# Refilling the experts' up matrices by halves of their rows, the down matrix between the halves

## The chip, the cores and the metric

The kernel runs on one core of a Trainium2 chip. Its time is device time in microseconds, the median of several runs. A kernel of this kind is a program with one stream of instructions for each engine: TensorE (PE, matmuls), VectorE (DVE), ScalarE (ACT), GpSimd (POOL) and SyncE (SP), which here does nothing but issue transfers. The streams meet only in semaphores. Transfers between device memory (HBM) and the on-chip memory (SBUF) are done by 16 DMA engines that work through queues: SP's transfers are queue 1 of the profile, GpSimd's indirect ones (gather and scatter by row numbers) are queue 0.

## What is computed

One decoder layer on 512 tokens of width 1024: a mixer (a recurrence and a differential attention), a mixture of experts, an embedding gate, and a last norm. All inputs are float32. This case is about the mixture of experts:

```python
# 64 experts, top 8 of them for each token, expert width 256
for each block of up to 128 tokens of one expert e:
    y = (silu(x @ w1[e]) * (x @ w3[e])) @ w2[e]      # w1, w3: 1024 x 256, w2: 256 x 1024
y_routed = sum over a token's 8 experts of y * weight
```

w1[e] and w3[e] are called the up matrices here, w2[e] the down matrix; each has 1 MB, so an expert costs 3 MB of weights, and 64 experts with two further blocks (for experts with more than 128 tokens) make 66 steps.

## The kernel before

After the mixer and the router (up to about 310 us) the expert loop runs from about 314 to 985 us, then the tail. Steps 0 to 3 and the last six are written out, the others stand in a hardware loop of four turns (`Fori`). A **turn** e of each engine holds work of several steps, so that they overlap:

- GpSimd gathers the token rows of step e+3 (L1754) and scatters the weighted results of step e-1 to `routed` (L1762). An expert's tokens stand in slots 0, 1, 2, ... of 128, one slot to a partition; unused slots have row numbers out of bounds and move nothing.
- TensorE transposes the gathered rows of e+1 (L2079), transposes the hidden of e-1 (L2103), does `up(e)` (L2092 to L2094, 24 matmuls) and `down(e-1)` (L2115 to L2121).
- For precision every float32 product is done in parts: ScalarE makes a rounded high part, VectorE subtracts it from the original and gets the low part, and TensorE multiplies high with high, high with low, and low with high. For the up matrices this is `split_up` on ScalarE (`RU` to `uh`, L931) and `split_up_lo` on VectorE (`RU`, `uh` to `ul`, L1449), each in two halves g = 0, 1: chunks 0 to 3 and 4 to 7 of both matrices' eight chunks (`up_half`). The down matrix is split for one of its two chunks only (`WD` to `LS`, L964, and L1465).
- The order on ScalarE in a turn: high part of the transposed tokens of e+1 (L919), hidden of e-1 (L970, L971), first half of the split of e+1, split of the down matrix of e-1, second half of the split of e+1, sigmoid/silu of e (L955), the two evacuations of the down result of e-1 (L980).
- The order on VectorE: one-hot and indices of later steps, low part of the tokens, first low part of e+1, low part of the down matrix of e-1 (L1465), the product of e (L1456), second low part of e+1.

Raw weights lie in two slots each, by the parity of the step: `RU[:, s]` holds both up matrices, `WD[:, s]` the down matrix. SP refills them. A raw up slot is free when VectorE has made both low parts of its step (semaphore `up_lo`, one count for each half); the down slot is free when TensorE has done the down matmuls (`dn_full`). In turn e SP waits for the low parts of e+1, issues w1 and w3 of e+3 (`refill_up`, L609 to L614), then waits for the down matmuls of e-1 and issues w2 of e+1 (`refill_dn`, L616 to L620). Each matrix goes in one transfer; a partition gets eight chunks of 256 numbers, which lie behind one another in HBM (8 KB). Every slot and matrix has its own semaphore (`up1_in`, `up3_in`, `dn_in`), and ScalarE waits for both up matrices ahead of its first half.

Of the kernel before, what the change touches and what calls it, by code (L numbers as in the profile page):

```python
# [20 lines left out]
KC = D // P  # L21
# [13 lines left out]
F = 256  # L35
# [15 lines left out]
STEPS = NE + 2  # L51
# [22 lines left out]
def build_layer(nc, x, p, positions, ln_mix, w_in, conv_w, conv_b, w_a, b_a, w_i, b_i, rg_lambda,  # L74
# [3 lines left out]
    with ctx:  # L78
        def sb(name, shape, dt=F32):
            return ctx.enter_context(nc.sbuf_tensor(name, shape, dt))  # L80

        def sem(name):
            return ctx.enter_context(nc.semaphore(name))
# [31 lines left out]
        RU = sb("RU", [P, 2, UPW])  # L115
# [27 lines left out]
        def by_matrix(buf):  # L143
            return buf.rearrange("p (w n) -> p w n", w=2)
# [4 lines left out]
        def up_half(buf, g):  # L149
            return by_matrix(buf)[:, :, g * (KC // 2) * F:(g + 1) * (KC // 2) * F]  # L150
# [226 lines left out]
        sh_add = sem("sh_add")  # L377
        xg_zero = sem("xg_zero")
        ws2_in = sem("ws2_in")
        up1_in = [sem(f"up1_in{s}") for s in range(2)]  # L380
        up3_in = [sem(f"up3_in{s}") for s in range(2)]
        dn_in = [sem(f"dn_in{s}") for s in range(2)]
        up_hi = sem("up_hi")
        up_lo = sem("up_lo")
# [111 lines left out]
        def expert_up(e):  # L496
            return (w1[0, bass.ds(e, 1)].rearrange("a (p c) f -> p (a c) f", c=KC),
                    w3[0, bass.ds(e, 1)].rearrange("a (p c) f -> p (a c) f", c=KC))

        def expert_dn(e):  # L500
            return w2[0, bass.ds(e, 1)].rearrange("a (p c) n -> p (a c) n", c=FC)
# [10 lines left out]
        def landed(e, s, extra):  # L512

            if isinstance(e, int):
                return 16 * (e // 2 + 1)
            if not extra:
                return (e - s) * 8 + 16 * (s // 2 + 1)
            return e * 16 + 16 * (1 - STEPS // 2)
# [14 lines left out]
        def _(eng):  # L533
# [43 lines left out]
            eng.dma_start(gain_p[:, :], ln_ple[0].rearrange("(p c) -> p c", c=KC)).then_inc(gain_p_in, 16)  # L577


            def load_up(e, s):  # L580
                for w, (src, landed_up) in enumerate(zip(expert_up(e), (up1_in, up3_in))):
                    eng.dma_start(by_matrix(RU[:, s, :])[:, w, :].rearrange("p (c f) -> p c f", c=KC), src).then_inc(landed_up[s], 16)

            def load_dn(e, s):
                eng.dma_start(wdn[s], expert_dn(e)).then_inc(dn_in[s], 16)
# [13 lines left out]
            for t in range(2):  # L599
                store_row(t)  # L600
            eng.wait_ge(mix_full, NT * HALVES)
            load_up(0, 0)
            for t in range(2, NT):
                store_row(t)
            load_up(1, 1)
            eng.wait_ge(sh_dn, NT * HALVES)
            load_dn(1, 1)

            def refill_up(e, s, step):  # L609
                src = expert_up(e)  # L610
                split = 2 * (step - 1) if isinstance(step, int) else eng.snap((step - 1) * 2)
                eng.wait_ge(up_lo, split)
                for w, landed_up in enumerate((up1_in, up3_in)):
                    eng.dma_start(by_matrix(RU[:, s, :])[:, w, :].rearrange("p (c f) -> p c f", c=KC), src[w]).then_inc(landed_up[s], 16)  # L614

            def refill_dn(e, s, step):  # L616
                src = expert_dn(e)
                dn_read = (step - 1) * HALVES if isinstance(step, int) else eng.snap((step - 1) * HALVES)
                eng.wait_ge(dn_full, dn_read)
                eng.dma_start(wdn[s], src).then_inc(dn_in[s], 16)  # L620

            refill_up(2, 0, 2)
            refill_up(3, 1, 3)
            for e in range(1, U):
                refill_up(e + 3, (e + 3) % 2, e + 3)
                refill_dn(e + 1, (e + 1) % 2, e + 1)
            with eng.Fori(1, NE // U - 1) as i:
                for s in range(U):
                    e_up = eng.snap(i * U + (s + 3))
                    e_dn = eng.snap(i * U + (s + 1))  # L630
                    refill_up(e_up, (s + 3) % 2, e_up)
                    refill_dn(e_dn, (s + 1) % 2, e_dn)

            eng.wait_ge(routes, 1)
            expert_of = list(range(NE)) + [eng.value_load(xtab[0:1, 0, j:j + 1], min_val=0, max_val=NE - 1) for j in range(2)]
# [3 lines left out]
            def load_gate(half):  # L639
                eng.dma_start(wpg[half], w_ple_gate[0].rearrange("(p c) n -> p c n", c=KC)[:, 4 * half:4 * half + 4, :]).then_inc(wpg_in[half], 16)  # L640

            for e in range(NE - U, STEPS - 1):
                if e + 3 < STEPS:
                    refill_up(expert_of[e + 3], (e + 3) % 2, e + 3)
                if e == STEPS - 2:
                    eng.wait_ge(up_lo, 2 * (STEPS - 1))
                    load_gate(0)
                refill_dn(expert_of[e + 1], (e + 1) % 2, e + 1)
            eng.wait_ge(up_full, STEPS - 1)
            load_gate(1)  # L650
            pairs = eng.value_load(xnum[0:1, 0:1], min_val=0, max_val=MAXX // 2)
            with eng.If(pairs > 1):
                with eng.Fori(1, pairs) as i:
                    for j in range(2):
                        e = eng.value_load(xtab[0:1, 0, bass.ds(i * 2 + j, 1)], min_val=0, max_val=NE - 1)
                        step = eng.snap(i * 2 + (NE + j))
                        up_src, dn_src = expert_up(e), expert_dn(e)
                        split = eng.snap(step * 2)
                        dn_read = eng.snap(step * HALVES)
                        eng.wait_ge(up_lo, split)  # L660
                        for w, landed_up in enumerate((up1_in, up3_in)):
                            eng.dma_start(by_matrix(RU[:, 1, :])[:, w, :].rearrange("p (c f) -> p c f", c=KC),
                                          up_src[w]).then_inc(landed_up[1], 16)
                        eng.wait_ge(dn_full, dn_read)
                        eng.dma_start(wdn[1], dn_src).then_inc(dn_in[1], 16)
            with eng.Else():
# [6 lines left out]
            for n in range(NT * PAIRS):  # L673
                t, g = divmod(n, PAIRS)
# [12 lines left out]
        def _(eng):  # L687
# [150 lines left out]
            for k in range(NSLOT + 1):  # L838
# [24 lines left out]
                if 1 <= k <= RC:  # L863
                    c = k - 1
# [56 lines left out]

            def split_up(e, s, extra=False, lower=None):
                w = 1 if extra else s % 2
                eng.wait_ge(up1_in[w], landed(e, s, extra))
                eng.wait_ge(up3_in[w], landed(e, s, extra))
                if extra:
                    eng.wait_ge(up_full, e)
                elif not isinstance(e, int) or e >= 2:
                    eng.wait_ge(up_full, e - 1)
                for g in range(2):  # L930
                    act.activation(up_half(uh[w][:, :], g), up_half(RU[:, w, :], g), ACT.Copy).then_inc(up_hi, 1)  # L931
                    if g == 0 and lower:
                        lower()

            for t in range(NT + 1):
                if t < NT:
                    eng.wait_ge(sh_up, t + 1)
                    if t >= 2:
                        eng.wait_ge(sh_h, t - 1)
                    act.activation(sgb[:, t % 2, :], PS[:, SH_BANK[t], 0:F], ACT.Sigmoid).then_inc(sh_sig, 1)  # L940
                if t:
                    eng.wait_ge(sh_T, t)

                    act.activation(hT[:, 0:FC, (t - 1) * P:t * P], PS[:, SHT_BANK[t - 1], 0:F].rearrange("p (c n) -> p c n", n=P),
                                   ACT.Copy).then_inc(sh_hT, 1)
                if t == 2:
                    eng.wait_ge(mix_full, NT * HALVES)
                    split_up(0, 0)
# [37 lines left out]
            def turn(e, s, first=False, last=False):  # L986
                if not last:
                    tx(e + 1, (s + 1) % U)
                if not first:
                    hidden_evac(e - 1, (s - 1) % U)  # L990
                if last:
                    split_dn(e - 1, (s - 1) % U)
                    eng.wait_ge(gain_p_in, 16)
                    eng.wait_ge(up_full, STEPS - 1)
                    for c in range(4):
                        gate_hi_part(c)
                if not last:
                    if first:
                        eng.wait_ge(sh_dn, NT * HALVES)
                    split_up(e + 1, (s + 1) % U, lower=None if first else lambda: split_dn(e - 1, (s - 1) % U))  # L1000
                sig(e, s)
                if not first:
                    down_evac(e - 1, (s - 1) % U)
# [1255 lines left out]
```

## Time and profile before

| | us |
|---|---|
| median of 3 runs (lowest, highest) | 1072.31 (1071.15, 1074.74) |
| the profiled execution | 1068.97 |
| its span, first to last instruction | 1067.4 |

| engine | busy us | share of the span |
|---|---|---|
| PE (matmuls) | 996.9 | 93% |
| DVE | 830.9 | 78% |
| ACT | 686.6 | 64% |
| POOL | 153.5 | 14% |

All rows of a profile come from one execution, so sums are made against 1068.97 us. A busy share is an average over stages. TensorE's matmuls overlap, and the profile models their ends, so a busy PE isn't PE at its peak: whether it was held up shows in the length of a turn. The releaser behind an arrow is the event that ended a wait; "issue" there means that the profile shows none.

### The profile page before, as it was taken

The page shows a single profiled execution, that of the slowest core. Times are in us where ns is not written, and L with a number is a line of the kernel's source. Part 1 is how long each engine was busy: PE and PEld are TensorE (multiplying, and loading weights), DVE is VectorE, ACT ScalarE, POOL GpSimd, SP SyncE. Part 2 cuts the span into 40 slices and gives each one's busy share as a digit, 9 for nine tenths or more (in the row PEclk, how much of TensorE's full clock was granted, in tenths as well). Part 3 has the DMA queues.
Part 4 walks back from the last instruction along what each step waited for, and adds up shares of the span by engine and source line. Part 5 has one row for each costly group of instructions (what it writes and reads, how often), then busy time and mean ns, then how long its engine had stood idle before and what let it go on. Part 6 is the DMA issues. An engine that isn't in the chain of part 4 may idle for free.

```text
span 1067.4 us, 15388 instructions
## 1 busy us (share of the span) xinstructions
PE 996.9 (93%) x4634; PEld 750.4 (70%) x4635; DVE 830.9 (78%) x1376; ACT 686.6 (64%) x1011; POOL 153.5 (14%) x159
## 2 busy tenths in 40 slices
PE   5999786989988999999999999999999999988896
PEld 4887465877446777777777777777777777766475
DVE  6636889543868788888888888888888888876896
ACT  5323887312136777777777777877877877766546
POOL 1001110000011121221221221221221212211000
PEclk9999999789999999999999999999999999999999
DMA  6422011415037999999998989988998999997871
GB/s 197 165 80 79 22 58 40 197 39 211 7 139 290 352 359 373 378 367 372 381 356 356 364 350 358 362 349 352 344 352 351 347 360 373 391 388 300 348 304 79
DMA packets 69522, 290.61 MB, mean 272 GB/s; under 512 B 22384, under 2 KB 22896, under 8 KB 43376
## 3 DMA queue, kind: packets, MB, share of 16 engines
q1 hardware_dynamic: 50192, 255.54, 62.2%
q0 software_dynamic: 19008, 33.60, 8.3%
q10 hardware_dynamic: 288, 1.05, 0.4%
q8 instruction: 18, 0.29, 0.1%
q14 instruction: 16, 0.13, 0.0%
HBM read 286.97 MB, written 38.80 MB: 305 GB/s over the span
## 4 chain that ended last, share of the span: by engine, by line
PE 36%; DMA 28%; DVE 19%; ACT 9%; issue 5%; SPq 2%; DVEq 0%; ACTq 0%; POOLq 0%
DMA WD<-in_w_dram 24%; DVE ul L1449 6%; ACT uh L931 4%; PE PS L1834 4%; PE PS L1836 4%; PE PS L1835 4%; PE PS L2115 3%; DMA RU<-in_w_dram 3%; PE PS L2094 3%; PE PS L2092 3%; PE PS L2093 3%; SPq L614 2%; PE PS L2188 1%; PE PS L2079 1%; DVE mx L1258 1%
## 5 line engine op out<-in xcount | busy, mean ns | idle before, releaser
L1449 DVE TENSOR_TENSOR ul<-RU,uh 128x2048 fp32r<-128x2048 f32 x132 | 302.0, 2288 | 70.4 <-ACT uh L931 70.4
L931 ACT ACTIVATE uh<-RU 128x2048 fp32r<-128x2048 f32 x132 | 253.6, 1923 | 8.1 <-issue 7.6
L2092 PE MATMUL PS<-ul,xgh 128*128 128x512 f32 x528 | 212.4, 402 | 0.0
L2094 PE MATMUL PS<-uh,xgl 128*128 128x512 f32 x528 | 206.6, 391 | 0.0
L2093 PE MATMUL PS<-uh,xgh 128*128 128x512 f32 x528 | 205.3, 389 | 0.0
L980 ACT ACTIVATE WK<-PS,wgt 128x512 f32<-128x512 f32 x132 | 90.9, 688 | 112.9 <-PE PS L2121 112.9
L1762 POOL DMA_INDIRECT routed<-WK,ixd x66 | 66.8, 1012 | 512.0 <-ACT WK L980 287.7
L2115 PE MATMUL PS<-WD,WK 128*128 128x512 f32 x264 | 134.8, 592 | 3.8 <-issue 1.9
L2094 PEld LDWEIGHTS PS<-uh,xgl 128*128 128x128 f32 x528 | 99.1, 188 | 22.1
L2093 PEld LDWEIGHTS PS<-uh,xgh 128*128 128x128 f32 x528 | 99.4, 188 | 19.2
L2092 PEld LDWEIGHTS PS<-ul,xgh 128*128 128x128 f32 x528 | 99.9, 189 | 18.2
L964 ACT ACTIVATE LS<-WD 128x1024 fp32r<-128x1024 f32 x66 | 70.3, 1066 | 39.6 <-DMA WD<-in_w_dram 39.3
L2119 PE MATMUL PS<-TS,LS 128*128 128x512 f32 x132 | 87.2, 661 | 7.3 <-DVE TS L1465 6.8
L1442 DVE TENSOR_TENSOR xgl<-PS,xgh 128x512 fp32r<-128x512 f32 x132 | 84.8, 685 | 2.2 <-ACT xgh L919 2.2
L1465 DVE TENSOR_TENSOR TS<-WD,LS 128x1024 fp32r<-128x1024 f32 x66 | 80.6, 1221 | 5.8 <-ACT LS L964 5.3
L1754 POOL DMA_INDIRECT WK<-hf_rows,ixg x66 | 68.7, 1040 | 90.6 <-issue 60.3
L2079 PEld LDWEIGHTS PS<-ident,WK 128*128 128x128 f32 x528 | 69.0, 191 | 8.7 <-DVE h L1399 1.6
L919 ACT ACTIVATE xgh<-PS 128x512 fp32r<-128x512 f32 x132 | 71.3, 596 | 5.4 <-PE PS L2079 5.4
L2079 PE MATMUL PS<-ident,WK 128*128 128x128 f32 x528 | 69.6, 275 | 1.3 <-DVE h L1399 0.8
L2119 PEld LDWEIGHTS PS<-TS,LS 128*128 128x128 f32 x132 | 24.7, 187 | 63.5 <-DVE TS L1465 47.4
L2115 PEld LDWEIGHTS PS<-WD,WK 128*128 128x128 f32 x264 | 49.4, 188 | 15.4 <-issue 2.3
L1834 PE MATMUL PS<-wl,ah 128*128 128x512 f32 x136 | 55.5, 408 | 2.4 <-DVE wl L1124 2.2
(293 smaller groups left out, 1625.8 us busy)
## 6 DMA issues: line engine op xcount, KB each, us to landing
RU<-in_w_dram SPq DMA_DIRECT2D x132, 1024.0 KB, 8.4
WD<-in_w_dram SPq DMA_DIRECT2D x66, 1024.0 KB, 12.9
TL<-routed SPq DMA_DIRECT2D x16, 1024.0 KB, 12.8
wraw<-in_w_in_dram SPq DMA_DIRECT2D x20, 512.0 KB, 5.5
wraw<-in_w_out_dram SPq DMA_DIRECT2D x8, 512.0 KB, 3.3
TL<-in_w_ple_gate_dram SPq DMA_DIRECT2D x2, 2048.0 KB, 10.9
h<-in_x_dram SPq DMA_DIRECT2D x4, 512.0 KB, 7.6
swu<-in_ws_dram SPq DMA_DIRECT2D x2, 1024.0 KB, 7.1
```

Of the source, the lines that this page charges most:

```text
L931: act.activation(up_half(uh[w][:, :], g), up_half(RU[:, w, :], g), ACT.Copy).then_inc(up_hi, 1)
L980: act.activation(yb[:, s % 2, n * BANK:(n + 1) * BANK], PS[:, 6 + n, :], ACT.Copy, scale=wgt[:, s:s + 1]).then_inc(half_out, 1)
L1442: v.tensor_tensor(xgl[:, s % 2, 4 * j:4 * j + 4, :], PS[:, 2 + j, :].rearrange("p (c n) -> p c n", n=P), xgh[:, s % 2, 4 * j:4 * j + 4, :] ...
L1449: v.tensor_tensor(up_half(ul[w][:, :], g), up_half(RU[:, w, :], g), up_half(uh[w][:, :], g), ALU.subtract).then_inc(up_lo, 1)
L1465: v.tensor_tensor(dn_first_lo[w], wdn[w][:, 0, :], dn_first_hi[w], ALU.subtract).then_inc(dn_lo, 1)
L1834: pe.matmul(PS[:, bank, :], ahi, blo, start=(q == 0 and n == 0), stop=False)
L2079: mm = pe.transpose(PS[:, 2 + j, c * P:(c + 1) * P], xg[:, s % 2, :].rearrange("p (q c) -> p c q", c=KC)[:, 4 * j + c, :], ident[:, :])
L2092: pe.matmul(up_bank(s % 2), xh, up_cols(ul[w][:, :], c), start=(c == 0), stop=False)
L2093: pe.matmul(up_bank(s % 2), xh, up_cols(uh[w][:, :], c), start=False, stop=False)
L2094: mm = pe.matmul(up_bank(s % 2), xl, up_cols(uh[w][:, :], c), start=False, stop=(c == KC - 1))
L2115: pe.matmul(PS[:, 6 + n, :], hTe[:, s % 2, 1, :], wdn[w][:, 1, cols_], start=True, stop=False)
L2119: pe.matmul(PS[:, 6 + n, :], hid_hi[s % 2], dn_first_lo[w][:, cols_], start=False, stop=False)
```

## The change

`load_up_half` loads chunks 4g to 4g+3 of both up matrices, a transfer for each matrix, 4 KB a partition. `refill_up` gets a half g and waits for that half's low part only: for the low parts of step e+1's half 0, `up_lo` at 2(e+1)+1, and for half 1, at 2(e+1)+2 (`step` in the code is e+3). In each turn SP now issues: half 0 of both up matrices, the down matrix, half 1 of both up matrices. The semaphores `up1_in` and `up3_in` (by matrix) become `up_in[g]` (by half, two transfers for each count), and ScalarE waits for each half ahead of that half's split.

```diff
+            def load_up_half(src, s, g):
+                rows_ = KC // 2
+                for w in range(2):
+                    eng.dma_start(by_matrix(RU[:, s, :])[:, w, g * rows_ * F:(g + 1) * rows_ * F].rearrange("p (c f) -> p c f", c=rows_),
+                                  src[w][:, g * rows_:(g + 1) * rows_, :]).then_inc(up_in[g][s], 16)
...
-            def refill_up(e, s, step):
+            def refill_up(e, s, step, g):
                 src = expert_up(e)
-                split = 2 * (step - 1) if isinstance(step, int) else eng.snap((step - 1) * 2)
+                split = 2 * (step - 1) + g - 1 if isinstance(step, int) else eng.snap(step * 2 + (g - 3))
                 eng.wait_ge(up_lo, split)
-                for w, landed_up in enumerate((up1_in, up3_in)):
-                    eng.dma_start(by_matrix(RU[:, s, :])[:, w, :].rearrange("p (c f) -> p c f", c=KC), src[w]).then_inc(landed_up[s], 16)
+                load_up_half(src, s, g)
...
-            refill_up(2, 0, 2)
-            refill_up(3, 1, 3)
+            for e in range(2, 4):
+                for g in range(2):
+                    refill_up(e, e % 2, e, g)
             for e in range(1, U):
-                refill_up(e + 3, (e + 3) % 2, e + 3)
+                refill_up(e + 3, (e + 3) % 2, e + 3, 0)
                 refill_dn(e + 1, (e + 1) % 2, e + 1)
+                refill_up(e + 3, (e + 3) % 2, e + 3, 1)
             with eng.Fori(1, NE // U - 1) as i:
                 for s in range(U):
                     e_up = eng.snap(i * U + (s + 3))
                     e_dn = eng.snap(i * U + (s + 1))
-                    refill_up(e_up, (s + 3) % 2, e_up)
+                    refill_up(e_up, (s + 3) % 2, e_up, 0)
                     refill_dn(e_dn, (s + 1) % 2, e_dn)
+                    refill_up(e_up, (s + 3) % 2, e_up, 1)
...
             for e in range(NE - U, STEPS - 1):
                 if e + 3 < STEPS:
-                    refill_up(expert_of[e + 3], (e + 3) % 2, e + 3)
+                    refill_up(expert_of[e + 3], (e + 3) % 2, e + 3, 0)
                 if e == STEPS - 2:
                     eng.wait_ge(up_lo, 2 * (STEPS - 1))
                     load_gate(0)
                 refill_dn(expert_of[e + 1], (e + 1) % 2, e + 1)
+                if e + 3 < STEPS:
+                    refill_up(expert_of[e + 3], (e + 3) % 2, e + 3, 1)
...
             def split_up(e, s, extra=False, lower=None):
                 w = 1 if extra else s % 2
-                eng.wait_ge(up1_in[w], landed(e, s, extra))
-                eng.wait_ge(up3_in[w], landed(e, s, extra))
                 if extra:
                     eng.wait_ge(up_full, e)
                 elif not isinstance(e, int) or e >= 2:
                     eng.wait_ge(up_full, e - 1)
                 for g in range(2):
+                    eng.wait_ge(up_in[g][w], landed(e, s, extra) * 2)
                     act.activation(up_half(uh[w][:, :], g), up_half(RU[:, w, :], g), ACT.Copy).then_inc(up_hi, 1)
```

The first two experts' up matrices (`load_up`) are loaded in the same halves.

## Rows read from the trace of the kernel before

**Rows 1.** The page: the chain by line, and queue 0 (packets, MB, share)

```profile
DMA WD<-in_w_dram 24%; DVE ul L1449 6%; ACT uh L931 4%; PE PS L1834 4%; PE PS L1836 4%; PE PS L1835 4%; PE PS L2115 3%; DMA RU<-in_w_dram 3%; PE PS L2094 3%; PE PS L2092 3%; PE PS L2093 3%; SPq L614 2%; PE PS L2188 1%; PE PS L2079 1%; DVE mx L1258 1%
...
q0 software_dynamic: 19008, 33.60, 8.3%
```

**Rows 2.** Windows, three turns: us, busy PE PEld DVE ACT POOL, clock, DMA share, GB/s

```profile
606.59:616.51 9.92, 9.92 (x50) 7.65 (x50) 8.56 (x13) 7.62 (x11) 2.02 (x2) 1.00 0.90 351
...
626.43:636.84 10.41, 10.20 (x51) 7.62 (x50) 8.54 (x13) 7.74 (x11) 2.03 (x2) 1.00 0.91 366
...
939.01:952.37 13.36, 10.22 (x46) 7.35 (x46) 7.78 (x10) 7.52 (x11) 2.02 (x2) 1.00 0.98 407
```

**Rows 3.** Timeline of SP: start, us, the issue of refills of up matrices

```profile
353.59 0.81 SPq L614 DMA_DIRECT2D RU<-in_w_dram  x2
...
615.81 0.81 SPq L614 DMA_DIRECT2D RU<-in_w_dram  x2
...
907.88 0.81 SPq L614 DMA_DIRECT2D RU<-in_w_dram  x2
```

**Rows 4.** The chain that ended last, in order of time: start, us, what

```profile
606.80 13.42 DMA WD<-in_w_dram
```

**Rows 5.** Timeline of ACT, then of DVE, turn from 606.59

```profile
605.56 0.69 ACT L980 ACTIVATE WK<-PS,wgt 128x512 f32<-128x512 f32 x1 [0.88 <-PE PS L2121]
...
607.41 1.95 ACT L931 ACTIVATE uh<-RU 128x2048 fp32r<-128x2048 f32 x1
609.85 1.06 ACT L964 ACTIVATE LS<-WD 128x1024 fp32r<-128x1024 f32 x1 [0.49 <-DMA WD<-in_w_dram]
610.82 1.90 ACT L931 ACTIVATE uh<-RU 128x2048 fp32r<-128x2048 f32 x1
612.62 0.36 ACT L955 ACTIVATE WK<-PS 128x256 f32<-128x256 f32 x1
...
609.39 2.29 DVE L1449 TENSOR_TENSOR ul<-RU,uh 128x2048 fp32r<-128x2048 f32 x1 [1.14 <-ACT uh L931]
611.60 1.22 DVE L1465 TENSOR_TENSOR TS<-WD,LS 128x1024 fp32r<-128x1024 f32 x1
...
613.35 2.29 DVE L1449 TENSOR_TENSOR ul<-RU,uh 128x2048 fp32r<-128x2048 f32 x1
```

**Rows 6.** Landing of the up transfer issued at 616.2; of all at L614

```profile
DMA to landing us min/median/max: 11.5/11.5/11.5
...
DMA to landing us min/median/max: 4.7/8.7/14.2
```

**Rows 7.** Timeline of all engines, turn from 626.43: the late splits and matmul

```profile
627.80 1.92 ACT L931 ACTIVATE uh<-RU 128x2048 fp32r<-128x2048 f32 x1 [0.40 <-issue]
...
630.56 1.06 ACT L964 ACTIVATE LS<-WD 128x1024 fp32r<-128x1024 f32 x1 [0.84 <-DMA WD<-in_w_dram]
...
633.23 0.50 PE L2119 MATMUL PS<-TS,LS 128*128 128x512 f32 x1 [0.21 <-DVE TS L1465]
```

**Rows 8.** Windows as in rows 2: the loop's middle, and two microseconds of it

```profile
345.00:918.00 573.00, 568.31 (x2730) 434.89 (x2730) 483.99 (x680) 435.90 (x570) 115.81 (x113) 1.00 0.93 360
...
616.00:618.00 2.00, 2.00 (x16) 1.73 (x16) 1.97 (x6) 2.00 (x6) 0.96 (x1) 1.00 0.71 231
```

**Rows 9.** Windows as in rows 2, the start of the loop

```profile
323.00:326.00 3.00, 3.00 (x14) 2.44 (x14) 3.00 (x8) 2.67 (x3) 0.00 (x0) 1.00 0.23 42
331.90:334.40 2.50, 2.50 (x21) 2.27 (x20) 2.22 (x8) 1.90 (x6) 0.33 (x1) 1.00 0.40 70
```

**Rows 10.** Queues (packets, MB, share) at 603 to 606, 1000 to 1010, 345 to 918

```profile
q1 hardware_dynamic: 139, 1.00, 78.9%
q0 software_dynamic: 135, 0.26, 22.5%
...
q1 hardware_dynamic: 1051, 4.04, 102.6%
...
q1 hardware_dynamic: 24479, 178.31, 80.0%
```

More of the change, by code:

```diff
@@ L379, in build_layer @@
         ws2_in = sem("ws2_in")
-        up1_in = [sem(f"up1_in{s}") for s in range(2)]
-        up3_in = [sem(f"up3_in{s}") for s in range(2)]
+        up_in = [[sem(f"up_in{g}{s}") for s in range(2)] for g in range(2)]
         dn_in = [sem(f"dn_in{s}") for s in range(2)]
@@ L577, in _ @@
             eng.dma_start(gain_p[:, :], ln_ple[0].rearrange("(p c) -> p c", c=KC)).then_inc(gain_p_in, 16)
+            def load_up_half(src, s, g):
[3 more added lines that the diff above has]
+                                  src[w][:, g * rows_:(g + 1) * rows_, :]).then_inc(up_in[g][s], 16)
             def load_up(e, s):
-                for w, (src, landed_up) in enumerate(zip(expert_up(e), (up1_in, up3_in))):
-                    eng.dma_start(by_matrix(RU[:, s, :])[:, w, :].rearrange("p (c f) -> p c f", c=KC), src).then_inc(landed_up[s], 16)
+                for g in range(2):
+                    load_up_half(expert_up(e), s, g)
             def load_dn(e, s):
@@ L620, in refill_dn @@
                 eng.dma_start(wdn[s], src).then_inc(dn_in[s], 16)
-            refill_up(2, 0, 2)
-            refill_up(3, 1, 3)
+            for e in range(2, 4):
+                for g in range(2):
+                    refill_up(e, e % 2, e, g)
             for e in range(1, U):
-                refill_up(e + 3, (e + 3) % 2, e + 3)
+                refill_up(e + 3, (e + 3) % 2, e + 3, 0)
                 refill_dn(e + 1, (e + 1) % 2, e + 1)
+                refill_up(e + 3, (e + 3) % 2, e + 3, 1)
             with eng.Fori(1, NE // U - 1) as i:
@@ L660, in _ @@
                         eng.wait_ge(up_lo, split)
-                        for w, landed_up in enumerate((up1_in, up3_in)):
-                            eng.dma_start(by_matrix(RU[:, 1, :])[:, w, :].rearrange("p (c f) -> p c f", c=KC),
-                                          up_src[w]).then_inc(landed_up[1], 16)
+                        for g in range(2):
+                            load_up_half(up_src, 1, g)
                         eng.wait_ge(dn_full, dn_read)
```

## The prediction

> **What bounds the kernel now.** I read the page first. By the share of busy time nothing but TensorE looks like a bound, yet the chain of waits puts 24% of the span on the arrival of the down matrices (WD), more than on any instruction [rows 1]. So the question is what a turn of the expert loop waits for, and that is read turn by turn. A turn that nothing holds up takes 9.92 us, measured from one expert's first up matmul to the next one's; others take 10.41 us or, once, 13.36 us [rows 2]. The first 9.92 us have TensorE busy throughout at the full clock, so 9.92 us is its floor. Between the refill issued at 353.59 and that at 907.88 lie 55 turns [rows 3]: 554.29 / 55 = 10.08 us each. Against 55 x 9.92 = 545.6 that leaves 8.7 us of stalls, and the turn of 13.36 us adds 3.4. About 12 us is therefore all that better timed transfers can ever win in the loop.
>
> What the stalls are: the down matrix issued at 606.80 arrives 13.42 us later, at 620.22 [rows 4], which is 4.4 us after the next refill has been issued at 615.81 [rows 3]. ScalarE splits it when it comes, as it does the one of the turn before at 609.85 [rows 5]. The second up matrix of that next refill, issued at 616.2, takes 11.5 us [rows 6], so it is there at 627.7, and the first split of that expert starts at 627.80 after 0.40 us of idling; it should have started 0.82 us after the turn's begin (607.41 less 606.59), at 627.25. The DVE chain behind it is late by the same half microsecond, and the matmul that needs the low part of the down matrix waits at 633.23 [rows 7]: that is the turn of 10.41 us. Both kinds of arrival are thus just in time or just late, the up matrices with a need at +0.8 us of the turn and the down matrix with a need at about +3.9 (its split must end by 611.60, when the low part starts, and takes 1.06).
>
> Whether the transfers are late because they are issued late or because the DMA engines are full decides this case. Over the loop their share is 0.93, but just behind the refill it falls to 0.71 [rows 8]. In that very stretch the down matrix issued at 606.80 is still arriving. So some of the 16 engines have run dry while the slowest still have 4 us of work left from the last refill. What differs between engines: queue 0 moved 33.60 MB in 132 gathers and scatters [rows 1], 0.2545 MB or 62 rows of 4 KB each; the slots of an expert fill from partition 0, so I take it (an estimate, the trace doesn't name an engine) that the engines of the lower partitions carry nearly all of these rows and the others almost none. The slow group never runs out of work between refills; its work per turn is the period, 10.08 us, just over TensorE's 9.92.
>
> **The change, part by part.** Each turn had three transfers of 1 MB: up, up, down. Now it has five: two of 0.5 MB (rows 0 to 3 of both up matrices) as soon as the first low part is done, then the down matrix, then the other two halves.
>
> Issue times. The first low part ends at 609.39 + 2.29 = 611.68, the second at 615.64 [rows 5], so the first halves are issued 3.96 us sooner. The down matrix no longer stands behind the second low part and two issues of 0.4 us; it waits for the down matmuls alone, whose last result is there when ScalarE takes it at 605.56 [rows 5]; so it goes out near 605.5 and not at 606.80, 1.3 us sooner. The second halves go out near 606.0, where both whole matrices go now. SP issues two transfers more a turn, 2 x 0.4 us of a queue that is idle otherwise; nothing is lost there. If the down matmuls are late, the second halves now wait behind them; they have a turn and a half until they are needed.
>
> Deadlines. Arrival order was up, up, down, with needs at +0.8, +0.8 and +3.9. It becomes first halves (+0.8), down (+3.9), second halves. These are needed when the second split starts, 610.82, +4.2; but that split may slip: behind it come the sigmoid at 612.62 and DVE's product and second low part at 613.35, and DVE idles 1.14 us before its next first low part [rows 5]. So +5.3 in all. The last byte of the 3 MB had to be there at +3.9; now it may come at +5.3. That is a gain of 1.4 us, **once**: a full group of engines that may lag 1.4 us more is still full. The other two deadlines get over 2 us of room each.
>
> The start. At 323 to 326 us the DMA share is 0.23 and at 331.9 to 334.4 it is 0.40 [rows 9]: before the loop fills up, the engines stand dry for 3.0 x 0.77 + 2.5 x 0.60 = 3.8 us because the next refill waits for the second low part. Issued 3.96 us sooner, the halves cover most of that; a 1 MB half lasts some 2.5 us, so some holes stay. I take 3.0 us of lead, once (ends 1.5 and 3.8). It reaches the end only because the loop is bound by these engines.
>
> The descriptors. A partition's piece of an up matrix is 8 KB in a row; a half is 4 KB. So 2 MB a turn go in 512 packets, not 256, and 32 more of a few bytes for the two added semaphores' updates. What a packet costs by itself, from a stretch with both sizes [rows 10]: 3 us x 16 engines = 48 engine-us; queue 1 took 37.9 for 139 packets and 1.00 MB, queue 0 took 10.8 for 135 packets and 0.26 MB. With a cost per packet and one per MB, these two give 9.6 ns a packet and 36.6 us a MB; as the shares add up to 101.4%, packets overlap by about 2.5 ns, which leaves 7 ns. 256 x 7 ns / 16 = 0.11 us a turn on every engine. Bounds: the late stretch in which queue 1 moves 4 KB rows alone costs 1.026 x 160 / 4.04 = 40.6 engine-us a MB. Against 37.9 that is (2.7 x 2.1) / 16 = +0.35 us a turn; against the average of the whole loop, 0.800 x 573 x 16 / 178.31 = 41.1, it is -0.07. I take +0.11, the value of the loop itself, and keep -0.07 to +0.35. For 62 refills: **+6.8 us** (ends -4 and +22).
>
> Here a page speaks against the change: the Trainium skill, "DMA: Bandwidth & Descriptors", "Rules for kernel authors", wants at least 1 MiB in a transfer, and its section "Bandwidth" has 2.0 us of fixed cost in each; a rival below says what that would be in this kernel.
>
> Other edits. ScalarE waited for both matrices ahead of its two splits; now it waits twice, ahead of each. The first wait is met sooner; the second stands behind the split of the down matrix, so behind it queue the second split, the sigmoid and the evacuations; its price is in the deadline of +5.3. The waits for up_full are unchanged. After the loop the two loads for the gate keep their place.
>
> Sum: +6.8 - 3.0 - 1.4 = +2.4 us, on the profiled execution's 1068.97 (span 1067.4 and 1.6 around it): 1071.4. The median of the runs, 1072.31, is 3.3 above the profiled one; so the median to expect is 1072.31 + 2.4 = **1074.7 us**.
>
> **The rivals.**
> 1. *The engines are not full, the issue was late.* Then the stalls go: 8.7 us, and up to 3.4 in the turn of 13.36. For it: the share is 0.93 on average [rows 8], and most turns run at TensorE's floor already. Against it: the last arrival always comes some 4 us after the next issue. The halves in 4 KB pieces could also be the cheaper ones (-0.07). Minus 6 to 12 us: about 1063 us (1061 to 1067).
> 2. *The small packets decide.* The slow engines are full, and a 4 KB packet costs what the late stretch shows. From the point where the price per turn is over 4.4 / 62 = 0.07 us the kernel loses; at 0.11 to 0.35 and with the lead used up it is (0.11 to 0.35) x 62 less 1.5 to 4.4: for the middle, 0.2, 12.4 - 4 = +8 us, 1080.
> 3. *The late second halves hold ScalarE.* If its tolerance is 0 and not 1.1 us, the gain of 1.4 shrinks to 0.3: +3.5, still in reach of the forecast, 1076.
> 4. *Each transfer pays a fixed time.* The soonest that an up matrix lands after its issue is 4.7 us, the median 8.7 [rows 6]; of the 4.7 the 1 MB itself is about 2.4 (37.9 / 16), so 2.3 us are latency. Were it paid per transfer in a full queue, two more a turn would be 2 x 2.3 x 62 = 285 us: 1357. Against it: the second up matrix of a refill is there at 627.7 [rows 6] and the down matrix behind it by 630.56 [rows 7], 2.9 us apart, rows of queue 0 included, so the latency lies beside the transfers ahead. That is also what the Trainium skill's rule would give if its 2.0 us were serial ("DMA: Bandwidth & Descriptors", "Latency and other measured facts", has most of it as a round trip); the trace disagrees while the queue is full.
>
> **How the numbers follow.** A measurement of this kernel can tell about 0.3%, 3.2 us. Forecast (no change that can be told, -3 to +3): 0.37, rival 3 inside it. Rival 1: 0.31. Rival 2: 0.31. Rival 4: 0.01. The range reaches from most of rival 1 to the middle and more of rival 2: 1064 to 1082. Faster 0.31, same 0.37, slower 0.32.
>
> **What would show it.** Right: issues of the up halves 4 us apart with the down matrix between them; no ScalarE idling ahead of a first split; a DMA share over the loop of 0.94 or more; turns still of 10.0 to 10.2 us, held by the second halves' arrival at ScalarE's second split, in the later part of the loop above all, while the first 15 to 20 turns run at 9.92; dry spells at the start gone; packets up by some 18 thousand, and queue 1's engine time per MB up by 1 to 2% in the loop. Wrong: all turns at 9.92 (the engines were never the bound), or a time per MB that is no higher.

## The result, and the profile after

The changed kernel takes 1087.37 us (median of 4 runs, 1080.45 to 1089.63) beside 1073.53 us for the kernel before (4 runs, 1071.15 to 1076.55): a ratio of 1.0117, 95% interval 1.0063 to 1.0170. That is slower by about 1.2%, clear of the noise, and above the predicted range of 1064 to 1082. A ratio is estimated here from the runs in the chip's faster state alone, so it need not equal the quotient of the two medians. The profiled execution took 1087.54 us, its span is 1085.8.

The page of the changed kernel, parts 1, 3 (queue, packets, MB, share of 16 engines), 4 (the chain by line), 5 (instructions: count, busy, mean, idle before and its releaser) and 6 (issues, KB each, us to landing). Lines below the changed loader have moved by 7 (L931 is now L938):

```profile
DMA packets 88531, 290.62 MB, mean 268 GB/s; under 512 B 24496, under 2 KB 25008, under 8 KB 79280
...
q1 hardware_dynamic: 69200, 255.54, 65.7%
...
DMA RU<-in_w_dram 12%; PE PS L2122 6%; PE PS L2099 5%; PE PS L2101 5%; PE PS L2100 5%; PE PS L1841 4%; DVE ul L1456 4%; DMA routed<-WK,ixd 4%; PE PS L1843 4%; PE PS L1842 4%; PE PS L2086 3%; PE PS L2126 2%; DMA TL<-routed 2%; PE PS L2128 2%; PE PS L2127 2%
...
L938 ACT ACTIVATE uh<-RU 128x2048 fp32r<-128x2048 f32 x132 | 254.7, 1931 | 112.7 <-DMA RU<-in_w_dram 112.4
...
L1463 DVE TENSOR_TENSOR WK<-WK,PS 128x256 f32<-128x256 f32 x66 | 27.8, 420 | 96.4 <-ACT WK L962 96.1
...
RU<-in_w_dram SPq DMA_DIRECT2D x264, 512.0 KB, 8.1
WD<-in_w_dram SPq DMA_DIRECT2D x66, 1024.0 KB, 14.3
```

The 24% of the chain that the down matrices had [rows 1] is gone; the up matrices have 12% in its place. ScalarE now idles 112 us ahead of its splits for them, and DVE idles 96 us ahead of the product that stands behind them.

Turns of the changed loop in windows (stretch: us, busy PE PEld DVE ACT POOL with counts, clock, DMA share, GB/s). First the two stretches of [rows 9], then an early turn, a late one, the last long one, and the middle of the loop, as in [rows 8]:

```profile
323.00:326.00 3.00, 2.77 (x13) 2.34 (x14) 3.00 (x5) 2.23 (x4) 0.00 (x0) 1.00 0.95 341
331.90:334.40 2.50, 2.50 (x15) 1.83 (x15) 2.50 (x4) 1.38 (x3) 0.00 (x0) 1.00 0.90 331
...
385.60:395.52 9.92, 9.92 (x50) 7.66 (x50) 8.46 (x12) 7.62 (x11) 2.03 (x2) 1.00 1.01 376
...
570.28:581.54 11.26, 10.19 (x51) 7.62 (x50) 9.87 (x13) 8.36 (x12) 2.53 (x2) 1.00 0.95 350
...
955.38:968.98 13.60, 10.51 (x47) 7.44 (x46) 6.17 (x12) 6.89 (x10) 2.03 (x2) 1.00 1.01 383
...
345.00:918.00 573.00, 558.84 (x2675) 425.12 (x2675) 464.95 (x667) 421.81 (x556) 128.66 (x112) 1.00 0.98 351
```

The dry spells at the start are gone (0.95 and 0.90, where they were 0.23 and 0.40). Over the loop the engines are busier, 0.98 after 0.93, and move less, 351 GB/s after 360. More engine time goes into each byte; not all of it costs time, as e4 and e5 below show.

What a slow turn looks like: ACT, then DVE and PE, in the turn from 570.28 (start, us, instruction, idle before and its releaser):

```profile
571.82 1.96 ACT L938 ACTIVATE uh<-RU 128x2048 fp32r<-128x2048 f32 x1
574.38 1.06 ACT L971 ACTIVATE LS<-WD 128x1024 fp32r<-128x1024 f32 x1 [0.61 <-DMA WD<-in_w_dram]
577.05 1.91 ACT L938 ACTIVATE uh<-RU 128x2048 fp32r<-128x2048 f32 x1 [1.61 <-DMA RU<-in_w_dram]
578.87 0.36 ACT L962 ACTIVATE WK<-PS 128x256 f32<-128x256 f32 x1
...
579.27 0.42 DVE L1463 TENSOR_TENSOR WK<-WK,PS 128x256 f32<-128x256 f32 x1 [1.39 <-ACT WK L962]
...
577.94 0.50 PE L2126 MATMUL PS<-TS,LS 128*128 128x512 f32 x1 [1.07 <-DVE TS L1472]
```

The second halves reach ScalarE at +6.8 us of the turn (577.05 less 570.28); the prediction's deadline for them was +5.3. Behind the split stand the sigmoid (L962), DVE's product and, through it, TensorE.

Where the 18.4 us between the two spans lie, worked out from the starts of each turn's first up matmul, where turn 0 begins with step 0's: turns 4 to 14 take 9.92 us each (10.14 before), together 2.4 us less; turns 15 to 59 take 10.42 (10.05 before), 45 x 0.37 = 16.7 us more; turns 60 to 62, with the loads for the gate, 1.2 more. The other 2.9 lie ahead of these turns and behind them.

### The profile page after: what moved, and what is told of

Same layout as the page of the kernel before. It is cut to its first block, busy times and chain, and to the rows that moved or that the text cites. A ratio compares the mean times of both kernels' runs of the same rounds, so it can differ in the third digit from the quotient of the medians.

```text
span 1085.8 us, 15722 instructions
## 1 busy us (share of the span) xinstructions
PE 1002.4 (92%) x4634; PEld 750.8 (69%) x4635; DVE 823.8 (76%) x1376; ACT 682.3 (63%) x1011; POOL 168.0 (15%) x159
## 4 chain that ended last, share of the span: by engine, by line
PE 48%; DVE 19%; DMA 19%; issue 8%; ACT 4%; SPq 1%; DVEq 0%; ACTq 0%; POOLq 0%
DMA RU<-in_w_dram 12%; PE PS L2122 6%; PE PS L2099 5%; PE PS L2101 5%; PE PS L2100 5%; PE PS L1841 4%; DVE ul L1456 4%; DMA routed<-WK,ixd 4%; PE PS L1843 4%; PE PS L1842 4%; PE PS L2086 3%; PE PS L2126 2%; DMA TL<-routed 2%; PE PS L2128 2%; PE PS L2127 2%
## 5 line engine op out<-in xcount | busy, mean ns | idle before, releaser
L938 ACT ACTIVATE uh<-RU 128x2048 fp32r<-128x2048 f32 x132 | 254.7, 1931 | 112.7 <-DMA RU<-in_w_dram 112.4
L1769 POOL DMA_INDIRECT routed<-WK,ixd x66 | 82.8, 1254 | 492.2 <-ACT WK L987 401.4
L987 ACT ACTIVATE WK<-PS,wgt 128x512 f32<-128x512 f32 x132 | 88.5, 686 | 55.3 <-PE PS L2128 54.6
L2126 PE MATMUL PS<-TS,LS 128*128 128x512 f32 x132 | 87.3, 662 | 18.4 <-DVE TS L1472 18.0
L1463 DVE TENSOR_TENSOR WK<-WK,PS 128x256 f32<-128x256 f32 x66 | 27.8, 420 | 96.4 <-ACT WK L962 96.1
L971 ACT ACTIVATE LS<-WD 128x1024 fp32r<-128x1024 f32 x66 | 70.9, 1074 | 13.1 <-DMA WD<-in_w_dram 12.7
```

The lines of the kernel that those rows point to most:

```text
L987: act.activation(yb[:, s % 2, n * BANK:(n + 1) * BANK], PS[:, 6 + n, :], ACT.Copy, scale=wgt[:, s:s + 1]).then_inc(half_out, 1)
L1769: g.indirect_dma_start(routed, bass.IndirectOffsetOnAxis(ap=ixd[:, s:s + 1], axis=0), yb[:, s % 2, :], None, bounds_check=CHOICES - 1, oob ...
L2126: pe.matmul(PS[:, 6 + n, :], hid_hi[s % 2], dn_first_lo[w][:, cols_], start=False, stop=False)
```

## The experiments

The median of the kernel before that belongs to a run stands in brackets; a run without one shares that of the run ahead of it. "Turns" are turns 15 to 59 unless others are named; engine time per MB is the share of queue 1 between 345 and 918 us x 573 x 16 over its MB, 41.1 before and 44.9 after, where queue 1 has

```profile
q1 hardware_dynamic: 39827, 174.34, 85.4%
```

**Only the size of the pieces (e1), only the five transfers (e2), only the number of transfers (e3).** In the kernel before, with its time and order of issue:

```diff
 e1: each up matrix still one transfer, but in 256 pieces of 4 KB
-  eng.dma_start(by_matrix(RU[:, s, :])[:, w, :]..., src[w])
+  eng.dma_start(raw_matrix(RU[:, s, :], w), src[w].rearrange("p (g c) f -> p g (c f)", g=2))
 e2: the changed kernel's half rows, all four at the old time, the down matrix last
-  refill_up(e_up, ..., 0); refill_dn(...); refill_up(e_up, ..., 1)
+  refill_up(e_up, ..., 0); refill_up(e_up, ..., 1); refill_dn(...)
 e3: each up matrix in two transfers of 64 partitions, pieces of 8 KB
+  for q in range(2):
+    eng.dma_start(by_matrix(RU[:, s, :])[q * 64:q * 64 + 64, w, :]..., src[w][q * 64:q * 64 + 64])
```

> The kernel before with one thing changed: the raw slot of the up matrices keeps the two halves of a matrix 4 KB apart, so each 1 MB transfer goes in 256 pieces of 4 KB in place of 128 of 8 KB; number, order and time of the transfers stay, and every row is still read whole. Theory P (the piece is what costs: each piece risks the same stretch, in the changed kernel 24 ns on average over the 159 ns of a 4 KB packet, in the kernel before 27 over 309): turns of about 10.3 us, ratio 1.012 to 1.025, packets of 4 KB at a mean near 183 ns. Theory S (half rows read at a stride of 8 KB are what costs): ratio 1.00 to 1.006, mean near 168 ns. Theory T (more transfers, or issues in mid-turn, cost): ratio 1.00 to 1.006.

Measured: 1085.14 us (1072.72), ratio 1.0099 (1.0064 to 1.0134), turns of 10.30 us. The turns are theory P's; the ratio lies between the ranges of the theories, nearest to P's.

> The changed kernel with its five transfers (four half-row transfers of 0.5 MB and the down matrix), but all issued where the kernel before issues: both halves after the second low part, the down matrix last. Theories P and S: as slow as the changed kernel or slower, since the lead and the later deadline are gone too, ratio 1.012 to 1.025. Theory T in its form that the moment of the issues costs: ratio 1.00 to 1.006; in its form that the number of transfers costs: 1.01 or more.

Measured: 1086.82 us, 1.0102 (1.0069 to 1.0134), a little under the 1.012 to 1.025 of P and S, and within T's form by number, which e3 was to test. Small pieces at the old time and in the old order give nearly the whole loss.

> The kernel before with each up matrix in two transfers of 64 partitions each, pieces of 8 KB, at the old time and in the old order: five transfers a turn, packets as before. Theories P and S: ratio 0.997 to 1.004, turns of 10.07 us. Theory T (the number of transfers costs): 1.01 or more.

Measured: 1477.77 us, 1.3715 (1.3627 to 1.3804). Theory T's "1.01 or more" takes this in, but it names no mechanism of this size. It was made to test the number of transfers, and it is the largest effect of all. Its window of the middle of the loop:

```profile
345.00:918.00 573.00, 428.48 (x1621) 289.79 (x1622) 293.26 (x409) 260.85 (x339) 68.56 (x68) 0.82 0.94 216
```

and its queue 1 in the same stretch (packets, MB, share):

```profile
q1 hardware_dynamic: 15601, 105.83, 80.8%
```

At a share of 0.94 the engines move 216 GB/s, for 360 before: 70.0 us of engine time per MB, and the median 8 KB packet of queue 1, the down matrices' included, took 589 ns (309 before). The clock granted here is 0.82 on average, with TensorE waiting a quarter of the time. As a test of the number of transfers e3 says nothing, since the shape of the transfer changed too.

**The order alone, with large pieces (e4).** The two parts of a split are the two matrices, not two halves of the rows: w1 goes after the first low part, then the down matrix, then w3. Three transfers, 8 KB pieces. Each part now holds all rows of one matrix, so TensorE waits for both low parts ahead of its first up matmul.

```diff
-  return by_matrix(buf)[:, :, g * (KC // 2) * F:(g + 1) * (KC // 2) * F]
+  return by_matrix(buf)[:, g, :]
...
+  eng.dma_start(by_matrix(RU[:, s, :])[:, g, :]..., src[g]).then_inc(up_in[g][s], 16)
```

> The changed kernel's order in time with whole 8 KB pieces: the two halves of a split are the two matrices in place of the two sets of rows, so w1 of step e+3 is issued after the first low part, then the down matrix, then w3 after the second: three transfers of 1 MB a turn. TensorE waits for both low parts before its first up matmul (the second ends 0.9 us before it in the kernel before). Theories P and S: only the lead and the later deadline are left of the change, so the time is that of the kernel before less up to 4 us, ratio 0.988 to 1.00. Theory T (issues in mid-turn cost): 1.01 or more. If TensorE's wait for the second low part bites (w3 arrives late), turns show it ahead of the up matmuls.

Measured: 1071.49 us, 0.9982 (0.9959 to 1.0006). Turns 4 to 14 take 9.92 us, turns 15 to 59 10.08; 25 turns in a row run at 9.92 before the first late one (the changed kernel has 12). TensorE's later start costs 2.3 us once: turns 0 to 3 take 42.97 us together, 40.72 before. Its window, with 11 GB/s more than the changed kernel, and below it the longest waits for an up matrix in it and in the changed kernel (us in total, times, longest):

```profile
345.00:918.00 573.00, 568.50 (x2738) 438.16 (x2739) 482.21 (x683) 433.73 (x570) 121.10 (x114) 1.00 0.97 362
```

```profile
ACT uh L935 <- DMA RU<-in_w_dram: 46.1, 34, 3.0
```

```profile
ACT uh L938 <- DMA RU<-in_w_dram: 98.8, 52, 3.2
```

The order gives a lead once, as the prediction had it (the whole kernel can't be told from before), and the time that the changed kernel loses is not in its order.

**Are the engines of the low partitions full (e5, e6, e9)?** The slots of an expert fill from 0, so its 62 gathered and scattered rows lie in the low partitions. Here the slots are numbered so that they spread over all partitions, in the changed kernel (e5), in the kernel before (e6) and in e4 (e9):

```diff
-  g.iota(slots[:, :, :], [[P, MAXB + 1], [1, P]], base=0, ...)
+  for b in range(MAXB + 1):
+    for h_ in range(2):
+      g.iota(slots[:, b, h_ * HALF:(h_ + 1) * HALF].rearrange("p (a e r) -> p a e r", a=2, e=8),
+             [[64, 2], [2, 8], [16, 4]], base=b * P + h_, ...)
```

> The changed kernel with one thing added: the slots of an expert's tokens lie over the partitions in another order (slot 0, 1, 2, ... on 16 different groups of partitions in turn), so that the rows gathered and scattered fall evenly on all 16 DMA engines and not on half of them. Theory G (the price of the change is paid by a full group of engines that carries the rows): that group's load falls by some 5 rows each way, 5 x 2 x 0.156 = 0.8 us a turn or so on each of its engines, under the 9.92 us of TensorE; turns of 9.92 to 10.0 us, ratio 0.988 to 0.998, that is 15 to 20 us under the changed kernel. Rival (the price is paid on the waits of ScalarE, by latency or order, not by a full group): 1.005 to 1.015 as the changed kernel.

Measured: 1058.96 us (1073.16), 0.9871 (0.9824 to 0.9919). Its window of the middle of the loop:

```profile
345.00:918.00 573.00, 573.00 (x2773) 442.67 (x2770) 492.43 (x693) 440.41 (x578) 119.07 (x116) 1.00 1.00 366
```

All 56 turns from 4 to 59 take 9.92 us; the ratio is a little better than theory G's 0.988 to 0.998. Nothing of the transfers' bytes, sizes or order differs from the changed kernel; only where the 62 rows lie.

> The kernel before with the same spread of the slots, nothing else. Theory G: the 8.7 us of stalls in the loop go, and part of the 3.4 in the turn with the extra loads: ratio 0.988 to 0.993. Rival (arrivals are late by latency): 0.997 to 1.003.

Measured: 1064.97 us, 0.9921 (0.9899 to 0.9942).

> The by-matrix kernel (whole 8 KB pieces, w1 of step e+3 after the first low part, then the down matrix, then w3) with the even spread of the slots over the DMA engines. With no engine full, TensorE's 9.92 us a turn bound every turn, as with the changed kernel and even slots: ratio 0.984 to 0.990, 1056 to 1061 us. If the three larger transfers leave the turn with the extra loads (wpp, p) late, that one turn costs 2 to 6 us more: 0.990 to 0.993.

Measured: 1062.75 us (1075.69), 0.9887 (0.9840 to 0.9933). So with the rows spread the change turns from a loss of 1.2% into a gain: 1058.96 against 1064.97 without it, 6.0 us. In the profiled executions it lies in turn 62, in which the loads for the gate come in between: 16.16 us in e6, 9.73 in e5 and in e9.

**What a piece costs (e7, e8, e10, e11).** e7 assigns the features to the transposes so that a half of an up matrix is 512 KB in one run of memory; pieces, transfers, time and order are the changed kernel's. e11 is e7 issued at the old time with the down matrix last, e8 has pieces of 2 KB in e1's form, e10 is e4 reading 8 KB of every 16 KB over two experts, so that it multiplies by other weights than the layer's.

```diff
 e7
-  w1[0, bass.ds(e, 1)].rearrange("a (p c) f -> p (a c) f", c=KC)
+  w1[0, bass.ds(e, 1)].rearrange("a (g p c) f -> g p (a c) f", g=2, c=KC // 2)
-  xg[:, s % 2, :].rearrange("p (q c) -> p c q", c=KC)[:, 4 * j + c, :]
+  xg[:, s % 2, :].rearrange("p (g q c) -> p g c q", g=2, c=4)[:, j, c, :]
 e10
+  m[0, bass.ds(e, 2)].rearrange("a (p c) f -> (a p) c f", c=2 * KC)[:, 0:KC, :]
```

> The changed kernel with another assignment of the 1024 features to partitions and chunks, so that half a matrix is one contiguous 512 KB in HBM (4 KB a partition, partitions 4 KB apart) where the changed kernel reads 4 KB of every 8. Piece size, number, order and time of the transfers stay. Theory P (pieces cost): as the changed kernel, 1.007 to 1.016. Theory S (the stride costs): 0.996 to 1.004.

Measured: 1074.67 us (1073.16), 1.0002 (0.9977 to 1.0027), turns of 10.19 us. Nearly all of the loss is gone although there are as many 4 KB pieces as in the changed kernel. The window of e7, for 0.98 and 351 GB/s of the changed kernel:

```profile
345.00:918.00 573.00, 567.61 (x2711) 437.96 (x2712) 474.94 (x678) 429.96 (x566) 127.54 (x114) 1.00 0.97 358
```

and its queue 1 in that stretch, 43.4 us of engine time per MB (0.840 x 573 x 16 / 177.43):

```profile
q1 hardware_dynamic: 40542, 177.43, 84.0%
```

> The kernel before with the up matrices in pieces of 2 KB (four a partition and matrix, whole matrices, three transfers a turn, old time and order). In 4 KB pieces this was 1.0099: 256 more pieces a turn. Theory P, in proportion to the pieces (768 more): 1.03, range 1.022 to 1.04. If only a full group's margin counts and not the pieces: under 1.02.

Measured: 1095.28 us, 1.0215 (1.0163 to 1.0266), turns of 10.37, just under P's range and above the other's. 768 added pieces cost 2.2%, 256 cost 1.0%: growing, but not in proportion. Both kernels also have e1's form, on which see e12.

> The by-matrix kernel (ratio 0.998, turns of 10.05 us) in which the up transfers read other bytes: 8 KB of every 16 KB over two neighbouring experts' matrices, so the results are not the layer's. Number, size, pieces, targets and times of the transfers stay. Theory S as a matter of HBM (half of every stretch skipped costs, whatever the piece): turns longer by 0.2 us or more, ratio 1.01 or more. If it is only 4 KB pieces at 8 KB that cost: ratio 0.996 to 1.003.

Measured: 1071.41 us (1075.69), 0.9964 (0.9940 to 0.9988), turns of 10.07, as e4. Gaps in what is read cost nothing at 8 KB pieces.

> The halves at the old time and in the old order (1.0102 with 4 KB read of every 8) with each half contiguous in HBM. Theory S: most of the price goes, ratio 1.000 to 1.005, the rest being 0.11 us a turn for the pieces. If at the old time the price is one of pieces or of the number of transfers: 1.008 or more.

Measured: 1071.56 us, 0.9965 (0.9940 to 0.9989), turns of 10.00. That is below the 1.000 to 1.005 expected. The same five transfers with the same waits and half rows (e2) stood at 1.0102. So the half rows, with 4 KB read and 4 KB left out in turn, are what costs there, as in the changed kernel against e7: two pairs that differ in the addresses read (and in the features' order) alone. That five transfers for three cost nothing e11 doesn't show by itself, since its ScalarE waits for the first halves only ahead of its first split, where the kernel before waits for both whole matrices.

**Why does e1 cost 1.0% and e11 nothing (e12, e13)?** e12 is e11 with one transfer for each up matrix, of two runs of 4 KB pieces, and ScalarE waits for both matrices ahead of its first split. e13 is e12 with the slots spread.

```diff
-  eng.dma_start(by_matrix(RU[:, s, :])[:, w, g * rows_ * F:(g + 1) * rows_ * F]..., src[w][g])
+  eng.dma_start(by_matrix(RU[:, s, :])[:, w, :].rearrange("p (g n) -> p g n", g=2), src[w])
...
-  eng.wait_ge(up_in[g][w], landed(e, s, extra) * 2)
+  if g == 0:
+      for m in range(2):
+          eng.wait_ge(up_in[m][w], landed(e, s, extra))
```

> As e11_contiguous_old_time (features split so that each half of a matrix is one contiguous 512 KB, issued at the old time), but with one transfer of 1 MB per up matrix, its 256 pieces of 4 KB written by one two-level pattern, as in e1_pieces_4kb; three transfers a refill instead of five. e1 cost 1.0% and e11 nothing, with 4 KB packets that last the same (179 ns). Theory A: the two-level form is the cost (SP takes 0.56 us for such an issue instead of 0.38, and the first packet of a refill that is issued just in time comes 0.4 us later): about 1.010 of before (1.006 to 1.014), turns 15 to 59 of 10.25 to 10.35 us. Theory B: the order of addresses is the cost (e1 reads the two 4 KB pieces of a partition one behind the other, rows of 8 KB pitch across partitions; e11 reads each half straight through): then this kernel is like e11, 0.997 to 1.000, turns of 10.0 us.

Measured: 1084.70 us (1074.47), 1.0097 (1.0069 to 1.0125), turns of 10.35. e1 and e12 share two things that e11 has not: the two-level transfer, and a first split that waits for the whole refill. Issues and queues between 345 and 918 us, of e12:

```profile
q1 hardware_dynamic: 38144, 174.21, 80.6%
...
RU<-in_w_dram SPq DMA_DIRECT2D x110, 1024.0 KB, 9.6
WD<-in_w_dram SPq DMA_DIRECT2D x55, 1024.0 KB, 13.6
```

and of e11:

```profile
q1 hardware_dynamic: 41001, 179.15, 82.2%
...
RU<-in_w_dram SPq DMA_DIRECT2D x228, 512.0 KB, 6.8
WD<-in_w_dram SPq DMA_DIRECT2D x57, 1024.0 KB, 11.9
```

Per MB the two take the same, 42.4 and 42.1 us, and in e12 the down matrix still arrives 1.7 us later. The price is not in the packets' engine time. Nor is it SP's time: an up transfer takes SP 0.56 us in e1 and 0.41 in e12 (0.38 before, medians). That part of e12's theory A falls. The waits between 345 and 918 us (us in total, times, longest) show where e12 loses its time:

```profile
ACT uh L937 <- DMA RU<-in_w_dram: 17.2, 28, 1.3
```

e1 has 20.7 us of waits ahead of its first splits (28 times), the kernel before 3.9 (8 times), e11 none. In turns 15 to 59 the last up transfer lands later than 0.76 us into the turn, where an unhindered first split starts, in 28 turns of e12 (16.9 us late in all) and in 23 turns of e11 (9.1 us in all): e11's ScalarE is then at work on the first halves. So, as an estimate from these landings, about 9 of the 17 us are the price of waiting for the whole refill, and at most the rest that of the transfer's form. A kernel with e11's transfers and e12's wait was not run, and the run with even slots cannot part the two either.

> As e12_contiguous_one_transfer (each up matrix one transfer of 256 pieces of 4 KB, issued at the old time, 1.0% slower than before) with the slots of an expert spread evenly over the DMA engines as in e5. Theory A: the two-level transfers lose their 0.3 us a turn only because a group of engines is full with gathered and scattered rows, so spreading the rows hides them as it hid the half rows: 0.987 to 0.993 of before, turns 4 to 59 of 9.92 to 9.97 us. Theory B: such a transfer itself starts or ends later, however the rows are spread, and the refill at the old time is then just too late: turns of 10.15 us or more, 1.000 of before or above.

Measured: 1067.47 us (1072.59), 0.9964 (0.9942 to 0.9986), turns of 10.01. This missed A's 0.987 to 0.993. I had forgotten that a turn with e7's features has a floor of its own, 9.98 and not 9.92 us (e14 below), 0.06 x 62 = 3.7 us or 0.35%. Less that, it is within 0.1% of e6: the price is gone once the group isn't full, and first splits wait for 1.6 us in all, not 17.2. Whether the form of a transfer delays a full group at all stays open.

**The fastest version (e5), with contiguous halves on top (e14).**

> The changed kernel with contiguous halves (e7, 1.0002 of before) and slots spread evenly (e5, 0.9871 of before, half rows of 4 KB in every 8). Theory A: with even slots the bytes of the half rows are hidden under TensorE in every turn, so contiguous halves add nothing: 0.986 to 0.990 of before, as e5. Theory B: the share of 1.00 in e5 says that the engines are nearly full again, and cheaper halves (13 us cheaper between after and e7) still show at the loop's ends: 0.980 to 0.985.

Measured: 1062.21 us, 0.9894 (0.9852 to 0.9937); all turns of 9.98 us. Cheaper halves add nothing where TensorE is the bound, and the features' order costs 0.06 us a turn. Of all that ran, e5 is the fastest: the change plus spread slots, 1.3% below before.

## Why the prediction was wrong

**What bounds the loop: right, and now shown.** A floor of 9.92 us a turn, a group of DMA engines filled by the gathered rows while others run dry: I had called it an estimate. e5, e6 and e9 move only those rows, and every turn from 4 to 59 is at 9.92 (e6: 53 of 56). No trace names an engine, so the group is seen only in this effect. Rival 1, engines not full, falls.

**Issue times, order and start: right; the lead was shorter.** SP's timeline in an early turn:

```profile
384.56 0.33 SPq L624 DMA_DIRECT2D WD<-in_w_dram  x1
385.15 6.52 SPq L582 DMA_DIRECT2D RU<-in_w_dram  x4
...
394.49 0.33 SPq L624 DMA_DIRECT2D WD<-in_w_dram  x1
395.06 6.52 SPq L582 DMA_DIRECT2D RU<-in_w_dram  x4
```

The down matrix goes out 1.04 us ahead of the turn from 385.60, 1.1 forecast. The second halves follow at 385.15, and the first halves of the refill after it end the group, going out by 391.67; their second halves follow at 395.06, with the down matrix at 394.49 between them, so that a refill's halves lie 4.2 us apart, 3.96 forecast. The start's gain, (0.95 - 0.23) x 3.0 + (0.90 - 0.40) x 2.5 = 3.4 us, lies within the 1.5 to 3.8 given. The lead lasts 12 turns, 15 to 20 forecast: the price used it up sooner.

**The deadlines: right in kind.** Between 345 and 918 us ScalarE waits for only 5 first splits, 1.9 us of its 98.8 (none was forecast), and the second halves hold it, as said. The 112 us of the profile's page look like rival 3, but that was a deadline of +4.2 in place of +5.3, worth 1.1 us once. Late halves are where a full group's shortfall shows; e5 keeps this order of waits and has none of it.

**The price of the transfers: this is the step that failed.** Taken: +0.11 us a turn, 256 pieces x 7 ns over 16 engines, with bounds of -0.07 to +0.35. Measured: 10.42 against e4's 10.08, the same order with large pieces, is +0.34, and against before +0.37, over the upper bound. The windows put it at (44.9 - 42.9) us per MB x 3.15 MB / 16 = 0.39. It has two parts.
- The pieces as such: e7 against e4, 10.19 - 10.08 = 0.11 us, the value taken. It takes in the two added transfers as well, and 0.06 of it is e7's higher floor in the turns that nothing holds up, so this part may be less.
- The half rows: the changed kernel against e7, 10.42 - 10.19 = 0.23 us, or 12.7 us of time. No row of before showed a transfer that skips every other 4 KB. I priced the change as "more packets of 4 KB" from rows in which the 4 KB packets lay side by side [rows 10], and never asked whether the addresses read were the same.

I had forecast queue 1's time per MB at 1 to 2% more; it is 9% more (41.1 to 44.9). Part of that costs no time: e4 has 42.9 at no cost, perhaps because transfers issued earlier have more beside them, which no run tests. So the forecast of this view missed, too, and the view alone would have overstated the price.

**The sum.** With +0.37 in place of +0.11, 62 turns make +22.9 - 3.0 - 1.4 = +18.5 us; the profiled difference is 18.6. The agreement is closer than its parts deserve, since turns 4 to 14 and 60 to 62 went by other rules. Rival 2, small packets decide, had the full engines, the side and the point of decision (0.07 us a turn), but not the mechanism: small packets by themselves cost 0.11 at most with these waits, and the half rows, which no rival names, the larger part. Its far end of 0.35, from the late stretch [rows 10], lies near the measured 0.34 by luck, since that stretch reads its 4 KB packets side by side. The -0.07 came from an average over 8 KB pieces, and bounded nothing.

**The rule on transfers under 1 MiB.** The fixed time isn't serial: e11 has five transfers for three and stands at 0.9965, and e7 differs from e4 by 0.11 us a turn with the pieces' price in it, where rival 4 needs 4.6; so rival 4 stays out. The 2.0 us that the prediction names stand in the Trainium skill, "DMA: Bandwidth & Descriptors", section "Anatomy of one DMA — SWDGE (gpsimd) path", for transfers that GpSimd issues; here SP issues them. The Trainium skill, "DMA: Bandwidth & Descriptors", "Rules for kernel authors", says of two transfers to disjoint halves of the partitions that they bring nothing, as they serialize. In e3 the measurement goes further, and it decides: the median 8 KB packet took 589 ns for 309, and the kernel 37% longer.

## What to carry to other kernels

When DMA engines seem the bound at a share below 1, ask which of them are full: gathers and scatters into the low partitions fill a few, and spreading those rows gave 0.8% with no change to a weight transfer, after which the reordering that had cost 1.2% gained 0.6%. Before splitting a transfer, write down which addresses each part reads: halves that are contiguous (or whole matrices in turn) cost little or nothing here, half rows cost 0.23 us for 2 MB. When two kernels are compared, check that a consumer waits for the same bytes in both: e11 and e12 differ in that as well as in their transfers. Price a new access form by the row nearest to it in form, even if it is far, and test it alone first.

## What the runs showed of the hardware that I had not expected

- With the up matrices in transfers over 64 partitions in 8 KB pieces the median 8 KB packet took 589 ns for 309, and the engines moved 216 GB/s at a share of 0.94, for 360 at 0.93 (e3). Why is not shown.
- 4 KB read of every 8 KB costs about 1.5 us of engine time per MB more than the same pieces side by side (44.9 against 43.4, over the up and down matrices together); 8 KB read of every 16 KB costs none (e10 against e4, 42.9 both). Why is not shown; that the memory side is less efficient at half rows is only argued.
- Up matrices in 4 KB pieces, one transfer each, cost 1.0% where ScalarE waits for the whole refill (e1, e12); in two transfers each, with ScalarE waiting by halves, nothing (e11), at nearly the same engine time per MB (41.9, 42.4 and 42.1). By the estimate above half of that is the wait; whether the form of the transfer has the rest is open. With the rows spread nothing of it can be told (e13).
